# New first-stage order, moved loads, output bias added during the attention steps, and row scaling split between ScalarE and GpSimd in a two-layer decoder kernel

## What was changed

- `P1SEQ` has a new order: the transposes x4 to x6 stand before p0.0, m7.9 and m10.12 come earlier, three transposes stand together before each piece that follows them.
- In stage C SP loads `wdT` and `scct` at c = 1 and `comb` and `quad` at c = 3 (all at c = 0 before), and the rows xo[0..7] at c = 3 (one), c = 4 to 6 (two each) and c = 7 (one) instead of one for each c. The store of x1d row 15 moves behind the `X` loads of c = 0. GpSimd issues `w_z` after weight tile 31 (15 before) and `w_oc` after tile 47 (31 before), and adds the bias to rows 0 to 2 after tiles 39, 47 and 55 and to rows 3 to 7 behind tile 63.
- For t = 8 to 15 GpSimd adds `b_out` to the finished row in `xt` (`pool_xb`, two tensor_tensor of 128x512), after `dve_xn1` of that row and before SP stores it; for t = 8 to 14 the bias lies in two halves of `s0r` that it loads after step 7. The late adds for rows 8 to 15 and the second copy of the bias are gone.
- Rows 8 to 11 get places in hT's second half, and `ycT` of quarter 3 its first part, so all eight late rows are loaded in one go when the z projections are done; quarter 3 on GpSimd waits for those projections instead of for `cout` of quarter 1.
- For rows 0 to 11 ScalarE multiplies by 1/rms (`act_xo`, a Copy with a per-partition scale over 128x1024) and GpSimd by the weight (`pool_fin`, a tensor_tensor of 128x1024). VectorE keeps rows 12 to 15.

```diff
-P1SEQ = """n0 n1 x0 n2 x1 n3 x2 n4 x3 n5 n6 p0.0 x4 x5 x6 p0.1 m7.9 p1.0 x7 p1.1 m10.12 x8 x9 p0.2 x10 p1.2 x11 x12
-p0.3 m13.16 p1.3 p2.0 x13 p2.1 x14 p2.2 x15 x16 p2.3 p0.4 p1.4 p2.4"""
+P1SEQ = """n0 n1 x0 n2 x1 n3 x2 n4 x3 n5 n6 x4 x5 x6 p0.0 m7.9 p0.1 x7 x8 x9 p1.0 m10.12 p0.2 p1.1 x10 x11 x12 p1.2 m13.16 p0.3 p1.3
+x13 x14 x15 x16 p2.0 p2.1 p2.2 p2.3 p0.4 p1.4 p2.4"""
...
+    xo = [rr[...] for i in range(8)] + [hTw[:, 4096 + i * 1024:5120 + i * 1024] for i in range(4)] + [rr[...] for i in range(8, 12)]
+    bobp = [s0r[:, 1, :], s0r[:, 3, :]]
+    ycT = [v.bitcast(BF16)... for v in (regY, regB[:, 6144:8192], regY, hTw[:, 0:2048])]
...
+    def sp_x1(t):
+        for n in range(2):
+            sp.wait_ge(*is_read(("out%d" % n, t)))
+        if t >= 8:
+            sp.wait_ge(S("pool_xb"), 2 * (t - 7))
+        sp.dma_start(out=x1d[t * 128:(t + 1) * 128, :], in_=xt[t % 2][:])...
...  # sp_C
                 if c == 0:
+                    sp_x1(15)
+                if c == 1:
                     sp.dma_start(out=wdT, in_=D["wdT"])...
                     sp.dma_start(out=scct, in_=D["scct"])...
+                if c == 3:
                     sp.dma_start(out=comb, in_=D["c_comb"])...
                     sp.dma_start(out=quad, in_=D["quad"])...
...
-                sp.dma_start(out=xo[c], in_=rows(x1d, c // 4, c % 4))...
+                for q in range(max(0, 2 * c - 7), min(8, 2 * c - 5)):
+                    sp.dma_start(out=xo[q], in_=rows(x1d, q // 4, q % 4))...
...
+        sp_y(6)
+        sp_y(7)
+        sp.wait_ge(*is_full(("cz", 31)))
+        sp.wait_ge(*is_full("czs"))
+        for q in range(8, 16):
+            sp.dma_start(out=xo[q], in_=rows(x1d, q // 4, q % 4)).then_inc(S("xo2_in%d" % (q // 12)), 16)
         for p in range(4):
             sp_out(0, p)
...  # pool_A, after the last sample state
+        for n in range(2):
+            pool.dma_start(out=bobp[n], in_=D["bobc"][:, 512 * n:512 * (n + 1)])...
+        for t in range(8, 13):
+            pool_xb(t)
         for c in range(8):
...
             if c == 2:
+                pool_xb(13)
                 pool.wait_ge(*is_full(("k", 15)))
...
             pool.dma_start(out=Wab[c], in_=D["w_ab"][c])...
+        pool_xb(14)
+    def pool_xb(t):
+        pool.wait_ge(S("dve_xn1"), t + 1)
+        for n in range(2):
+            half = xt[t % 2][:, 512 * n:512 * (n + 1)]
+            pool.tensor_tensor(out=half, in0=half, in1=bobc[...] if t == 15 else bobp[n], op=ALU.add).then_inc(S("pool_xb"), 1)
+    def pool_fin(q):
+        if q == 0:
+            pool.wait_ge(S("fg_in"), 16)
+        pool.wait_ge(S("act_xo"), q + 1)
+        pool.tensor_tensor(out=xo[q], in0=xo[q], in1=fgbc, op=ALU.mult).then_inc(S("pool_fin"), 1)
     def pool_C():
+        pool.wait_ge(S("bobc_in"), 16)
+        pool_xb(15)
...
-            if g == 15:       # w_z
+            if g == 31:
-            if g == 31:       # w_oc
+            if g == 47:
-            if g % 8 == 7 and g > 8:
-                pool_row(g // 8 - 1)
-        pool_row(7)
+            if 39 <= g < 63 and g % 8 == 7:
+                pool_row(g // 8 - 4)
+        for q in range(3, 8):
+            pool_row(q)
...
-                if b == 3 and c % 2:
-                    pool_row(8 + c // 2)
-        for q in range(12, 16):
-            pool_row(q)
+                if b == 2 and c % 2:
+                    pool_fin(c // 2)
+        for q in range(4, 12):
+            pool_fin(q)
...
+    def act_xo(q):
+        act.wait_ge(S("act_r2"), 1 if q < 4 else 2 if q < 8 else q - 5)
+        act.activation(out=xo[q], in_=xo[q], func=AF.Copy, scale=rstd2[:, q:q + 1]).then_inc(S("act_xo"), 1)
...  # act_C; i = 0 to 3, after the two sl of quarter 2
+            act_xo(i)
...
         act_fin(1, 4, 8)
         for i in range(4):
+            if i < 2:
+                act_xo(4 + 2 * i)
+                act_xo(5 + 2 * i)
             act_sq(8 + i)
             act_fin(2 + i, 8 + i, 9 + i)
+            if i > 1:
+                act_xo(4 + 2 * i)
+                act_xo(5 + 2 * i)
         act.wait_ge(*is_full(("xq", 1)))
...  # dve_C
-            dve_fin(i)        # rows 0 to 3, between the dve_ln of quarter 2
-                dve_fin(4 + i // 2)
-                dve_fin(8 + i // 2)
+            if i in (4, 6):
+                dve_fin(10 + i // 2)
+        dve_fin(14)
```

More of the change, by code:

```diff
@@ L97, in build_nc @@
     bobc = rr[:, 16 * 1024:17 * 1024]
-    xo = [rr[:, i * 1024:(i + 1) * 1024] for i in list(range(8)) + [0, 1, 2, 3] + [8, 9, 10, 11]]
     identb = sb("identb", [128, 128], BF16)
@@ L125, in build_nc @@
     hT = sb("hT", [128, 8, TOK + NP], BF16)
-    bobc2 = hT[:, 0, 0:TOK].bitcast(F32)
+    hTw = hT[:].rearrange("p k n -> p (k n)").bitcast(F32)
+    xo = [rr[:, i * 1024:(i + 1) * 1024] for i in range(8)] + [hTw[:, 4096 + i * 1024:5120 + i * 1024] for i in range(4)] + [rr[:, i * 1024:(i + 1) * 1024] for i in range(8, 12)]
     esA = ExitStack()
@@ L433, in sp_A @@
         sp.dma_start(out=D["ccs"][:, 0:29, :], in_=D["scc"][:, 1:30, :]).then_inc(S("out_ccs"), 16)
-        for t in range(16):
-            for n in range(2):
-                sp.wait_ge(*is_read(("out%d" % n, t)))
-            sp.dma_start(out=x1d[t * 128:(t + 1) * 128, :], in_=xt[t % 2][:]).then_inc(S("x1_row%d" % (t % 2)), 16)
+        for t in range(15):
+            sp_x1(t)
             if t < 14:
@@ L479, in sp_C @@
                         sp.wait_ge(S("x1_row%d" % i), 256)
-                sp.dma_start(out=xo[c], in_=rows(x1d, c // 4, c % 4)).then_inc(xo_in(c)[0], 16)
+                for q in range(max(0, 2 * c - 7), min(8, 2 * c - 5)):
+                    sp.dma_start(out=xo[q], in_=rows(x1d, q // 4, q % 4)).then_inc(xo_in(q)[0], 16)
             if c > 0:
@@ L520, in sp_C @@
         for n in range(2):
-            sp.wait_ge(S("dve_fin"), 16 + n)
+            sp.wait_ge(S("dve_fin"), 4 + n)
             sp.dma_start(out=rows(D["y"], 3, 3)[:, 512 * n:512 * (n + 1)], in_=xo[15][:, 512 * n:512 * (n + 1)]).then_inc(S("out_last"), 16)
-        for q in range(7, 15):
+        for q in range(8):
             sp.wait_ge(*xo_out(q))
@@ L596, in pool_A @@
                 pool_s0(j + 4)
+        pool.wait_ge(S("s0_dma1"), 32 * 8)
+        pool.wait_ge(S("s0_dma3"), 32 * 8)
+        for n in range(2):
+            pool.dma_start(out=bobp[n], in_=D["bobc"][:, 512 * n:512 * (n + 1)]).then_inc(S("s0_dma%d" % (2 * n + 1)), 16)
+        pool.wait_ge(S("s0_dma1"), 32 * 8 + 16)
+        pool.wait_ge(S("s0_dma3"), 32 * 8 + 16)
+        for t in range(8, 13):
+            pool_xb(t)
         for c in range(8):
@@ L637, in pool_C @@
                 u = 8 * (b // 2) + c
-                if c == 0 and b >= 2:
-                    pool.wait_ge(*is_full(("cout", b - 2, 3, 1)))
+                if c == 0 and b == 2:
+                    pool.wait_ge(*is_full(("cout", 0, 3, 1)))
+                if c == 0 and b == 3:
+                    pool.wait_ge(*is_full(("cz", 31)))
+                    pool.wait_ge(*is_full("czs"))
                 pool.wait_ge(S("act_sl"), k + 1)
@@ L1031, in pe_cout @@
         for c in range(8):
-            mm = pe.matmul(bk(key)[:], ycT[b % 2][:, c, 128 * p:128 * (p + 1)], Woc[:, c, n * 512:(n + 1) * 512], start=(c == 0), stop=(c == 7))
+            mm = pe.matmul(bk(key)[:], ycT[b][:, c, 128 * p:128 * (p + 1)], Woc[:, c, n * 512:(n + 1) * 512], start=(c == 0), stop=(c == 7))
         mm.then_inc(*fills(key))
@@ L1771, in dve_add @@
         dve.wait_ge(*is_full(key))
-        if n == 0:
+        if n == 0 and q < 8:
             dve.wait_ge(S("pool_row"), q + 1)
+        if n == 0 and q in (8, 12):
+            dve.wait_ge(S("xo2_in%d" % (q // 12)), 64)
         half = xo[q][:, n * 512:(n + 1) * 512]
@@ L1835, in dve_C @@
         dve.tensor_tensor(out=xos[:], in0=xos[:], in1=quad[:, 0, :], op=ALU.add).then_inc(S("dve_xosb"), 1)
-        for i in range(4):
-            dve_fin(i)
-            dve_ln(2, 2 * i)
-            dve_ln(2, 2 * i + 1)
+        for i in range(8):
+            dve_ln(2, i)
         dve.wait_ge(S("dve_xosb"), 1)
@@ L1854, in dve_C @@
                 dve.scalar_tensor_tensor(out=xos[:], in0=xos[:], scalar=rstd2[:, 16:17], in1=quad[:, 1, :], op0=ALU.mult, op1=ALU.mult).then_inc(S("dve_fins"), 1)
-            if i % 2:
-                dve_fin(8 + i // 2)
-        for i in range(3):
-            dve_fin(12 + i)
+            if i in (4, 6):
+                dve_fin(10 + i // 2)
+        dve_fin(14)
         dve.wait_ge(S("act_r2"), 10)
```

42 lines of the change are left out of this document (16 added, 26 removed).

## The computation

```python
def even_layer(h, ...):                       # layer 0, h = rmsnorm(x)
    q, k, v, g, a_low, hb, gate_b, gate_c, z_b = split(h @ w_in)
    o, s_new = gla_mix(q*dk**-0.5, k, v, logsigmoid(a_low @ w_up + b)/16, s0)  # gated linear attention, 4 heads
    o = rmsnorm(o) * silu(g)
    y, _ = causal_dwconv(gate_c * hb, buf, w_sconv)        # width 3
    y = gate_b * y * silu(z_b)
    return concat([o, y]) @ w_out                          # x = x + this
def odd_layer(h, ...):                        # layer 1, h = rmsnorm(x)
    a, a_gate, z = split(h @ w_in + b_in)
    y, _ = causal_dwconv(a * sigmoid(a_gate), buf, w_dw)   # width 31
    y = silu(layernorm(y + b_dw)) * silu(z)
    return y @ w_out + b_out                               # x = x + this
# the output is rmsnorm(x, final_norm_g) of both prompt and samples, and the new states
```

## Where the time went without the edit

| | |
|---|---|
| runs, median | 1012.82 us |
| the profiled execution | 1014.85 us |
| its span on the slowest core (core 0) | 1013.8 us |
| spans of the eight cores | 995.0 to 1013.8 us |
| TensorE busy | 893.2 us (88% of the span) |
| VectorE, ScalarE, GpSimd busy | 538.5, 459.1, 234.6 us |
| stage P1, core 0 | to about 284 us |
| stage P2, core 0 | to about 689 us |
| stage C, core 0 | to the end |

### Its profile

The page is one execution under the profiler, slowest core; times in us unless marked ns, Lnnn a source line. Parts: engine busy times, 40 slices in busy tenths (PEclk is TensorE's granted clock), DMA queues, the critical chain, the costliest instruction groups (busy, mean ns, idle before and its releaser), DMA issues.

```text
span 1013.8 us, 17809 instructions; the slowest of 8 cores (995.0 to 1013.8 us)
## 1 busy us (share of the span) xinstructions
PE 893.2 (88%) x5635; PEld 480.5 (47%) x5695; DVE 538.5 (53%) x980; ACT 459.1 (45%) x941; POOL 234.6 (23%) x220
## 2 busy tenths in 40 slices
PE   1758999999969999999999999989959999989965
PEld 1334555555534444444444444445535565554422
DVE  3454766565545555555544444444326555277767
ACT  4242422222225655555555555543323344567453
POOL 3000010000010322222100000003636466144493
PEclk9888999999979999999999999999979999999988
DMA  9990059910034443343211111195685754653735
GB/s 228 234 176 11 2 85 167 173 34 1 1 87 103 153 147 125 125 128 133 87 60 43 42 43 42 47 180 159 180 189 145 194 143 127 168 150 125 229 125 210
DMA packets 64711, 121.73 MB, mean 120 GB/s; under 512 B 6751, under 2 KB 41071, under 8 KB 63437
## 3 DMA queue, kind: packets, MB, share of 16 engines
q1 hardware_dynamic: 51501, 76.28, 24.3%
q0 software_dynamic: 13120, 44.31, 21.8%
HBM read 109.42 MB, written 40.57 MB: 148 GB/s over the span
## 4 chain that ended last, share of the span: by engine, by line
PE 68%; ACT 11%; DVE 7%; issue 6%; DMA 5%; SPq 1%; POOL 1%; ACTq 0%; DVEq 0%; POOLq 0%; another core or an unknown queue 0%
PE ps L674 21%; PE ps L733 12%; PE ps L961 9%; PE ps L809 5%; PE ps L801 5%; PE ps L1008 3%; PE ps L976 3%; PE ps L1032 2%; DMA sb_cc<-ud 1%; DMA sb_rr<-x 1%; ACT sb_om L1180 1%; ACT L1225 1%; DVE sb_hT L1432 1%; ACT sb_xn L1223 1%; DMA sb_rr<-x1d 1%
## 5 line engine op out<-in xcount | busy, mean ns | idle before, releaser
L674 PE MATMUL ps<-sb_hT,sb_Wsc 128*128 128x416 bf16 (+1 forms) x1280 | 234.4, 347 | 22.9 <-DVE sb_hT L1432 22.9
L674 PEld LDWEIGHTS ps<-sb_hT,sb_Wsc 128*128 128x128 bf16 x1280 | 127.6, 100 | 127.0 <-issue 34.4
L733 PE MATMUL ps<-sb_rr,sb_hT 128*128 128x512 bf16 x747 | 173.9, 384 | 1.3 <-issue 0.3
L733 PEld LDWEIGHTS ps<-sb_rr,sb_hT 128*128 128x128 bf16 x768 | 75.0, 99 | 85.9 <-issue 6.4
L961 PE MATMUL ps<-sb_hT,sb_rr 128*128 128x416 bf16 (+1 forms) x640 | 113.0, 338 | 0.7 <-DVE sb_cc L1700 0.7
L618 POOL TENSOR_TENSOR sb_cc<-sb_cc 128x640 bf16<-128x640 f32 x64 | 79.3, 1274 | 98.2 <-PE ps L976 61.1
L961 PEld LDWEIGHTS ps<-sb_hT,sb_rr 128*128 128x128 bf16 x640 | 62.0, 98 | 49.4 <-issue 0.8
L565 POOL DMA_DIRECT2D sb_s0r<-sgla x32 | 22.6, 708 | 238.1 <-DVE sb_yT L1471 140.8
L1223 ACT ACTIVATE sb_xn<-sb_xt 128x1024 bf16<-128x1024 f32 x16 | 16.9, 1057 | 117.8 <-PE ps L834 100.0
L1032 PE MATMUL ps<-sb_rr,sb_cc 128*128 128x512 bf16 x250 | 58.7, 392 | 12.7 <-DVE sb_rr L1775 9.6
L1700 DVE SCALAR_TENSOR_TENSOR sb_cc<-ps,sb_smalls,sb_cc 128x416 bf16<-128x416 f32 (+1 forms) x40 | 37.9, 949 | 51.2 <-ACT sb_cc L1345 51.0
(11 more groups left out here) (249 smaller groups left out, 1339.6 us busy)
## 6 DMA issues: line engine op xcount, KB each, us to landing
sb_rr<-x SPq DMA_DIRECT2D x16, 512.0 KB, 17.1
sb_xt<-x SPq DMA_DIRECT2D x16, 512.0 KB, 4.2
sb_s0r<-sgla POOLq DMA_DIRECT2D x32, 256.0 KB, 3.1
glas<-sb_s0r POOLq DMA_DIRECT2D x32, 256.0 KB, 3.1
x1d<-sb_xt SPq DMA_DIRECT2D x16, 512.0 KB, 2.8
...
```

Of the source, the lines that this page charges most:

```text
L674: mm = pe.matmul(bk(key)[:, :n], Wsc[c % 5][:, g, kc, :], hT[:, kc, 416 * b:416 * b + n], start=(kc == 0), stop=(kc == 7))
L733: mm = pe.matmul(bk((nm, t))[:nt(t), :], hT[:, kc, col0(t):col0(t) + nt(t)], WG[nm][:, kc, :], start=(kc == 0), stop=(kc == 7))
```

## Forecast, written ahead of the run

TensorE was taken as the bound nearly everywhere, with waits and low clock in three places. Terms -21 - 11 + 1 + 0 - 7 = -38 us on 1014.85 gave 977, median 975; range 962 to 990.

## On the chip

New time over old: 0.9684, so faster.

The changed kernel took 0.9684 of the time of the kernel before, 95% interval 0.9632 to 0.9735. The profiled execution took 981.96 us against the 1014.85 us of the one before, so 33 us went. The forecast was 38 us less: 977 for an execution like the profiled one and 975 for the median, with a range of 962 to 990.

A forecast was written before the change was run, and what follows sets the result against it.

The forecast's parts named there:

- P1: First stage, to 284.1 us: the new order of pieces and transposes removes most TensorE pauses; -21 us, bounds -17 and -26.
- rival C: First stage: TensorE's clock stays at 1.2 GHz through the pauses; 1023 us, over 1033 if longer; chance 0.03.
- Loads in stage C: Moved loads free the store and reload of ud before the second convolution: -11 us, with +1 for collisions elsewhere.
- I keep +1 for it here: Stage C: allowance for moved w_z and w_oc colliding with other transfers; +1 us, bounds 0 and +8.
- rival A: Stage C, c = 4 to 6: w_z or w_oc stalls another ud reload, 7 to 8 us; 983 us, chance 0.16.
- the sign that I had named for being wrong: Stage C: a reload wait over 5 us on the slowest core would show the prediction wrong.
- The -11: Second convolution's wait for the ud reload goes; the maximum over cores falls by 11 us.
- Bias, 0: Attention steps: GpSimd's bias adds, 1.2 us per half row, add nothing to TensorE's path; 0 us, bounds -0.5 and +4.
- The end, -7: End of stage C: late rows loaded earlier, scaling split over ScalarE and GpSimd; -7 us, bounds -11 and 0.
- the catch: Last cout quarter: TensorE's fourth group waits 6 us for ScalarE to read ("xq", 1) behind its copies.
- B: Rival at the end of stage C: ScalarE takes all the gain, end term 0; 982 us, chance 0.12.

## Afterwards

### Why the prediction was right or wrong

- **P1, -21: right, and for its reasons.** -21.8 on the slowest core, 20 us alone; places and sizes of the pauses hold within 0.5 us. The rival C, a clock that stays low, did not come.
- **Loads in stage C, -10: wrong.** It was -0.7 in the trace and nothing alone. The gain at the second convolution was real; the step that failed is "I keep +1 for it here" for the moved `w_oc`. I had seen on core 7 of before that a 4 MB load ahead of a reload costs 7 us, made that rival A, and gave it 0.16, since the new stage had lost scct. But I never set GpSimd's issue time beside SP's: in the 48 traces it came 0.5 to 5.8 us behind SP's first reload DMA, SP needs over 3 us for its eight, and eight cores draw. The trace of before had the order on every core. Rival A is what happened, at 9 to 10 us and a clock of 0.74 for its 7 to 8; its 983 is the time of the run to 1 us, and the sign that I had named for being wrong, a reload wait over 5 us on the slowest core, was there. The -11 was too large by itself as well. It took the maximum over cores 0, 3 and 4, but core 7 ended at 1010.3 us with no wait at the second convolution, only the one behind `w_oc`. As long as that one stayed, the slowest core could fall by 3.5 us, not 11.
- **Bias, 0: right.** An add of half a row cost 1.27 us (1.2 taken), and the stage did not grow.
- **The end, -7: the mechanism was right, the size too small.** The new wait came as described, 5.27 us for 6, the clock took 1.5 for 2. Two terms were mis-sized. Up to the last matmul I had 5.4 less 2, and it was 5.4 (94.5 to 89.0 us). The tail behind it was -5.2 (11.8 to 6.6), not -3.2. Of this VectorE's scalings are 3.0, near what I had counted, and 2.2 came between them and the end, where the stores on SP's list had stood bunched, though SP's list is a view of the profile like any other.
- **And what the wait was worth.** I called the wait for ("xq", 1) the catch. Taking it away gave 1.7 us, since VectorE's scalings beside GpSimd's products and then the stores took up the rest. That ScalarE's and GpSimd's share of the scaling would pay was not tested by my sum; it does not, as it stands.
- **The sum.** 977 was the time with a clean stage C. It was missed by 5: 9.3 too good for the loads, 3.7 too little for the end, 0.5 elsewhere. The 2 us from there to 975, the step to the median, did not come either (981.33 to 982.14 over the runs). The chance of 0.93 for faster by 2% held because rivals A and B lay on that side too.
